# GpSimd scales the old delta-rule states, VectorE adds the updates in 512-column operations

**Profile.** How to read it: one execution, slowest core, us unless ns; L and a number is a source line. 1 busy time by engine, 2 the same in 40 slices (tenths; PEclk the granted TensorE clock), 3 DMA queues, 4 the chain that set the end, 5 groups by cost and what they waited for, 6 DMA issues and landing times.

```text
span 1455.5 us, 29603 instructions
## 1 busy us (share of the span) xinstructions
PE 1429.1 (98%) x11042; PEld 1360.3 (93%) x11042; DVE 899.4 (62%) x1495; ACT 748.6 (51%) x1227; POOL 159.7 (11%) x226
## 2 busy tenths in 40 slices
PE   9999999999999999999999999999999999999997
PEld 8999998999977999999999999998877699999997
DVE  6655535988977685554376555348755548655434
ACT  6555425668665565553256555345533336555423
POOL 0111000000210001110001111001144301111000
PEclk9999999999999999999999999999999999999999
DMA  6444443433422334434435444443499752444441
GB/s 241 161 157 148 145 144 124 145 139 124 154 101 79 129 116 158 159 145 145 144 117 174 144 144 147 159 159 137 155 292 286 220 175 99 167 148 158 152 145 65
DMA packets 50632, 221.90 MB, mean 152 GB/s; under 512 B 6689, under 2 KB 23074, under 8 KB 28530
## 3 DMA queue, kind: packets, MB, share of 16 engines
q1 hardware_dynamic: 39026, 190.61, 37.7%
q0 software_dynamic: 6192, 24.64, 4.9%
q10 hardware_dynamic: 5328, 5.51, 1.2%
HBM read 213.96 MB, written 6.77 MB: 152 GB/s over the span
## 4 chain that ended last, share of the span: by engine, by line
PE 92%; DVE 5%; ACT 1%; issue 1%; DMA 0%; DVEq 0%; ACTq 0%
PE psum L271 15%; PE psum L272 15%; PE psum L276 15%; PE psum L370 8%; PE psum L371 8%; PE psum L369 8%; PE psum L2542 2%; PE psum L2500 2%; PE psum L2371 1%; DVE w_lo L259 1%; PE psum L1305 1%; DVE parx_sb L462 1%; PE psum L1432 1%; DVE y L447 1%; PE psum L314 1%
## 5 line engine op out<-in xcount | busy, mean ns | idle before, releaser
L259 DVE TENSOR_TENSOR w_lo<-raw,w_hi 128x2048 fp32r<-128x2048 f32 x161 | 373.4, 2319 | 296.2 <-ACT w_hi L252 296.1
L252 ACT ACTIVATE w_hi<-raw 128x2048 fp32r<-128x2048 f32 x156 | 299.0, 1916 | 352.3 <-PE psum L371 207.7
L271 PE MATMUL psum<-h_hi,w_hi 128*128 128x320 f32 x1520 | 453.2, 312 | 0.6 <-DVE arena L1189 0.6
L272 PE MATMUL psum<-h_lo,w_hi 128*128 128x320 f32 x1520 | 450.3, 310 | 0.0
L271 PEld LDWEIGHTS psum<-h_hi,w_hi 128*128 128x128 f32 x1520 | 286.4, 188 | 2.2 <-DVE arena L1189 0.9
L272 PEld LDWEIGHTS psum<-h_lo,w_hi 128*128 128x128 f32 x1520 | 286.7, 189 | 0.8
L276 PE MATMUL psum<-h_hi,w_lo 128*128 128x320 f32 x1520 | 254.6, 310 | 0.0
L276 PEld LDWEIGHTS psum<-h_hi,w_lo 128*128 128x128 f32 x1520 | 231.4, 188 | 0.3 <-DVE w_lo L259 0.3
L369 PE MATMUL psum<-hid_hi,w_hi 128*128 (+1 forms) x704 | 217.6, 309 | 0.0
L370 PE MATMUL psum<-hid_lo,w_hi 128*128 (+1 forms) x704 | 217.6, 309 | 0.0
L371 PE MATMUL psum<-hid_hi,w_lo 128*128 (+1 forms) x704 | 217.6, 309 | 0.0
(11 more groups left out here) (447 smaller groups left out, 1946.4 us busy)
## 6 DMA issues: line engine op xcount, KB each, us to landing
raw<-wts SPq DMA_DIRECT2D x162, 1024.0 KB, 4.8
h_plain<-cache_t POOLq DMA_DIRECT2D x44, 160.0 KB, 3.9
h_plain<-cache_t SPq DMA_DIRECT2D x44, 160.0 KB, 3.5
arena<-s POOLq DMA_DIRECT2D x4, 1024.0 KB, 7.6
sgs<-arena POOLq DMA_DIRECT2D x4, 1024.0 KB, 4.2
marena<-cache_t POOLq DMA_DIRECT2D x20, 160.0 KB, 3.6
marena<-cache_t SPq DMA_DIRECT2D x20, 160.0 KB, 3.5
raw<-cache_c SPq DMA_DIRECT2D x16, 128.0 KB, 3.8
```

Of the source, the lines that this page charges most:

```text
L252: act.activation(w_hi[c0 % 2][:, :], raw_of(c0, pair)[:, :], ACT.Copy).then_inc(hi_ready, 1)
L259: eng.tensor_tensor(w_lo[c0 % 2][:, :], raw_of(c0, pair)[:, :], w_hi[c0 % 2][:, :].bitcast(F32), ALU.subtract).then_inc(lo_ready, 1)
L271: pe.matmul(outs[n], wtile(w_hi, c0, n * K + k), src_hi(k), start=(k == 0), stop=False)
L272: pe.matmul(outs[n], wtile(w_hi, c0, n * K + k), src_lo(k), start=False, stop=False)
```

**Timings so far.**

| what | before |
|---|---|
| time, median of 3 runs | 1455.77 us (1454.7 to 1458.45) |
| profiled execution, its own time | 1457.35 us |
| profiled execution, span | 1455.5 us |
| mean granted PE clock | 0.993 |
| PE busy | 1429.1 us (98%) |
| PEld busy | 1360.3 us (93%) |
| DVE busy | 899.4 us (62%) |
| ACT busy | 748.6 us (51%) |
| POOL busy | 159.7 us (11%) |
| chain that ended last, by engine | PE 92%, DVE 5%, ACT 1%, issue 1% |

**Reference program.**

```python
def step(S, inp):
    u_i, w_i, qk_i, qg_i, kdec_i, gl_i = inp
    v_new = u_i - jnp.einsum('bhck,bhkv->bhcv', w_i, S)
    o = jnp.einsum('bhck,bhkv->bhcv', qg_i, S) + jnp.einsum('bhij,bhjv->bhiv', qk_i, v_new)
    S = S * jnp.exp(gl_i)[..., None, None] + jnp.einsum('bhck,bhcv->bhkv', kdec_i, v_new)
    return S, o
```

**Patch.** Before, one DVE operation per head and sample, 32 in a group, multiplies 128 columns of the old state by a factor per partition and adds the update from PSUM. After it, POOL multiplies the old states by their factors in place, one operation of 1024 columns per head (8 samples x 128) with the factors broadcast along 128 columns, four in a group. It begins once PE has finished level 3 of unit 0, which lies behind PE's last reading of the old states. DVE then adds the updates, 512 columns (four samples of one head) in one operation, eight in a group. DVE's additions of a half wait for POOL's two operations of that half, and the semaphore of finished states counts 8 in a group where it counted 32.

```diff
-        POOL_CORE = ["decay1", "Q0", "decay2", "Q1", "Q2"]
+        POOL_CORE = ["decay1", "Q0", "decay2", "Q1", "Q2", "S0_00", "S0_02", "S0_11", "S0_13"]
         packed_at = lambda g, what: 3 + count(POOL_CORE, g, what)
-        NSU = 2 * 4 * 4
+        NSU = 2 * 4
...
             def states(s, rows):
                 dve.wait_ge(su_done, 2 * g + s + 1)
+                dve.wait_ge(packed, packed_at(g, ("S0_02", "S0_13")[s]))
                 for r in rows:
                     i = 2 * (r // 2) + s
-                    for n in range(4):
-                        b = 4 * (r % 2) + n
-                        one = S0[:, s0_of(i), b, :]
-                        dve.scalar_tensor_tensor(out=one, in0=one, scalar=EGL[:, g, i, 1 + b:2 + b],
-                                                 in1=bank[SUB[r]][:, n * P:n * P + P], op0=ALU.mult, op1=ALU.add) \
-                           .then_inc(s0_ready, 1)
+                    four = S0[:, s0_of(i), 4 * (r % 2):4 * (r % 2) + 4, :]
+                    dve.tensor_tensor(four, four, bank[SUB[r]][:, :].rearrange("p (b v) -> p b v", b=4), ALU.add) \
+                       .then_inc(s0_ready, 1)
...
             core_pool_first(pool, g)
+            pool.wait_ge(pad_ready, g + 1)
+            pool.wait_ge(x_done, x_at(g, 3, 0))
+            for s in range(2):
+                for i in (s, s + 2):
+                    one = S0[:, s0_of(i), :, :]
+                    pool.tensor_tensor(one, one, EGL[:, g, i, 1:9].unsqueeze(2).to_broadcast([P, DEC_B, P]), ALU.mult) \
+                        .then_inc(packed, 1)
             pool.wait_ge(s0_ready, NSU * g + NSU // 2)
```

**Forecast.** The prediction took PE and its exchanges with ACT and DVE at each level as the bound, state operations off the path. DVE's savings and POOL's additions summed to 0 us on the path, give or take 1: 1455.5 us, range 1452.5 to 1459.5.

**Effect.** Run time stayed within half a per cent, up by 0.44%.

| what | after |
|---|---|
| time, median of 7 runs | 1461.6 us (1458.8 to 1465.47) |
| kernel before, median of 7 runs, the three shown above among them | 1454.7 us (1453.4 to 1458.45) |
| ratio after / before | 1.0044, 95% interval 1.0029 to 1.0059 |
| profiled execution, its own time | 1458.8 us |
| profiled execution, span | 1457.1 us |

The account below looks back on a forecast made before the run.

Parts of the forecast that it names:

- the term for the added POOL work: Recurrent core: eight POOL operations, at most 2.1 us each, on idle POOL, ready before DVE wants them; 0 us on path.
- strongest counter-case: Serial levels: SBUF disturbance makes DVE operations half as long again, scaling late; 4 us per group, 1464 us; given little.
- What DVE gives back: State operations: four 512-column additions, about 2.7 us, replace 16 taking 4.22; 1.5 us per half, 6 in kernel, none on path.
- Where the scaling starts: Group 0: POOL starts after level 3 at about 409.2 us, scaling the first half by 413.4 and the second by 417.5.
- Its time per operation: POOL's 1024-column scaling: at most 2.1 us for one and 8.3 us for four, estimated from 1.03 us for 512 columns.

**Why the prediction was wrong.**

The forecast was no change (1455.5 us, between 1452.5 and 1459.5); the kernel took 1461.6 us against 1454.7 before, 0.44% more by the ratio (interval 0.29% to 0.59%).

- **The main cause: POOL's scaling reads SBUF while DVE runs operations with two SBUF inputs on the serial levels, and each of these is held up until about the end of the POOL operation that it meets.** Each of the four multiplications in a group delayed one DVE operation: in group 0 0.69 us became 1.48, 0.49 became 1.85 and 2.18, and one of 0.69 became 1.72. That is 4.9 us of DVE's time per group. Ahead of the state operations the levels grew by 2.5 us in group 0 and 3.0 us in group 1, 5.5 us in the profiled execution; the rest of DVE's 4.9 us fell where PE did not wait for DVE. With the scaling alone added to the old kernel (multiplying by ones, all 32 old state operations kept) it took 1462.89 us against 1455.44 of the kernel before. With POOL writing at the same place and under the same waits, but reading nothing, it took 1455.21 us. The Trainium skill, "SBUF — State Buffer", section "Who interferes with whom", states that a DVE instruction with two SBUF inputs contends with a GpSimd instruction that reads SBUF, and not with one that only writes it, that outside DVE's 2-port modes one with at most one SBUF input does not contend, and that the contention is an exclusive lock. The traces agree: DVE's operations beside POOL's memsets stayed at 0.68 and 0.49 us, those with an input from PSUM stayed at 0.41 us beside POOL's reads, and where only two multiplications ran at that place, the third DVE operation, which began 0.27 us after POOL's end, was back at 0.48 us.
- **The step that failed** was the term for the added POOL work, put at 0 us on the path because POOL was idle there and its results would be ready in time. They were ready in time: DVE never waited for one. But an idle engine isn't free when its reads hold up the engine on the path: what was put at 0 measured 5.5 us in the profiled execution. The prediction named this disturbance as its strongest counter-case (some 4 us a group, 1464 us), and gave it little, though its total of 8 us was nearer than the forecast. Two things in it did not come so. DVE's operations did not all stretch by half: four in a group grew to 2.1 to 4.5 times their length, since each waited for the rest of a POOL operation of 2.1 to 2.3 us, and the others kept theirs; and DVE never waited for the scaled states.
- **Why it was given little**: the prediction saw no stretch where POOL's operations in the kernel before overlap DVE's. Inside the core that is so, but there the evidence is of the wrong kind: where POOL multiplies a 512-column decay at 433.30 us, DVE runs L1727, which reads PSUM, and where it forms a 256-column difference at 435.19, DVE runs L1697, which reads PSUM as well. In the feed-forward stages the right pair was there, and it showed the stretch. DVE's split of the weights (L259, both inputs in SBUF) takes 2.29 us, as at 605.12, where POOL's product L781 ends ahead of it. The two overlap 13 times in the kernel before, and each time the split is longer: 2.65 or 2.66 us in the 12 cases where it begins 0.5 us before the product ends, and 2.40 us at 46.79, where it begins 0.26 us before. From the timeline of the kernel before:

```profile
29.43 0.87 POOL L781 TENSOR_TENSOR f_gu<-f_g,f_u 128x320 f32<-128x320 f32 x1 [2.67 <-DVE f_u L739]
29.80 2.65 DVE L259 TENSOR_TENSOR w_lo<-raw,w_hi 128x2048 fp32r<-128x2048 f32 x1 [0.52 <-ACT w_hi L252]
...
605.12 2.29 DVE L259 TENSOR_TENSOR w_lo<-raw,w_hi 128x2048 fp32r<-128x2048 f32 x1 [1.15 <-ACT w_hi L252]
```

- **What DVE gives back was right, and worth nothing.** Four additions were forecast at 2.7 us, in place of 4.22 us for 16 old operations; they took 2.48 us. The chain of waits did not pass through them: with the additions alone, and no scaling, the kernel took 1455.02 us against 1455.44 before.
- **Where the scaling starts** was misread by 3.5 us. The matmuls that release it were taken for those at 408.76 us of the old trace; they are the ones at 405.08. So POOL ran beside the end of level 3, level 4 and the start of level 5. (The counter-case's "about 7 us" of DVE work during the scaling was 4.9 us in the stretch that it was meant for, 409.2 to 417.5, and 6.0 us in the one where POOL ran, both in the old trace.) Its time per operation was forecast as at most 2.1 us; it was 1.9 us beside operations out of PSUM and 2.1 to 2.3 us beside the others.
- **The clock adds to it, and less than the waiting does.** The delayed DVE operations leave PE idle (2.22 us at one place in group 0), and in the 3 us after it the granted clock was 0.56, where it was 1.00 for the same matmuls before. But 2.3 of group 0's 2.5 us were lost before these matmuls began, and during group 1's levels the clock stayed at 1.00 (450 to 465 us). The slow matmuls took 0.2 us more than the same work before, part of which had been waits for ACT; I estimate from that that they cost between 0.2 and 1.0 of the 5.5 us. In the kernel with the scaling alone the clock stayed down for longer: 410 to 420 us ran at 0.71, and eight matmuls took 2.02 us in place of 1.10. The step from the 5.5 us to the 6.4 us of the ratio is not explained: its interval (4.2 to 8.6 us) holds both, and the profiled execution, with a mean granted clock of 0.995, was the fastest of its kernel's seven; the slowest had 0.990.

With two of the four multiplications in a group moved behind the levels, where DVE copies and adds out of PSUM, the kernel took 1457.29 us against 1455.93 of the kernel before (ratio 1.0008, interval 0.9999 to 1.0018): POOL does the same work, and most of the loss is gone. The place decides the cost.

**What to carry to other kernels.**

Before moving work to GpSimd, list what VectorE runs beside it, by where the inputs lie: here operations with both inputs in SBUF were held up by a GpSimd operation that read SBUF, and those with an input from PSUM were not. Put such work beside the latter. Judge from overlaps of the same kind, and look for them in the whole trace: no wait names this loss, since the held-up operation is shown as busy, but the longest members of a group of equal operations give it away (2.66 us against 2.29 here). And if the operations that are relieved are not in the chain of waits, even a free move brings nothing, so any interference that it adds is pure loss.

**What the runs showed of the hardware.**

- VectorE's `scalar_tensor_tensor` with both tensors in SBUF is held up by GpSimd's 1024-column multiplications just as `tensor_tensor` is: 0.49 us of work in 320 columns took 1.85 and 2.18 us, and a `tensor_tensor` of 512 columns, usually 0.69 us, took 1.48 to 2.38 us.
- One VectorE operation with two SBUF inputs got through per GpSimd operation: rows of four GpSimd operations delayed four VectorE operations in each group, and rows of two delayed two. GpSimd loses too, but less: a pair took 4.65 us beside two such VectorE operations and 3.75 us beside additions out of PSUM.
- The one that begins first is not held up: GpSimd's 320-column product took 0.87 to 0.89 us whether VectorE's weight split ran into it or not, and a VectorE operation that began 0.11 us ahead of GpSimd's first multiplication took its usual 0.69 us.
- A 2.22 us wait of TensorE was followed by a granted clock of 0.56 over 3 us. There it cost between 0.2 and about 1.0 us (an estimate from the same matmuls before); after a like wait of 2.21 us, in the kernel with the scaling alone, the clock was 0.50 over 415 to 420 us, and eight matmuls took 2.02 us in place of 1.10.
